# Cross-attention with three score tiles in flight and a new order of its loads, roundings and copies; odd loop with roundings ahead of the sigmoid parts

## The edit

Cross-attention: the scores use three banks (0, 1, 7), three columns of the statistics and three buffers of exponentials (the third lies in memory that another stage uses); the transposes of the exponentials use bank 6 alone. The value tile of the memory goes to bank 5 in the first head too, with its first three chunks before the loop and the rest inside it (V_CHUNKS). The first head's units 10 to 13 are rounded inside the loop (LATE_UNITS), unit 14 ahead of the copies of the head's output and unit 15 behind them, and a small Exp is done before the loop. SyncE issues the samples' key rows of the first head ahead of the value weights, and the value rows ahead of all (first head) or the last two (later heads) of the output units. The head's output is rounded in three parts instead of two (Y_PARTS). Odd loop: unit 14 is rounded ahead of the first Silu, unit 15 ahead of the second.

```diff
+ESLOTS, SLOTS, AHEAD = 3, 3, 3
+O_PARTS = 3
...
+    V_EARLY = 3
+    V_CHUNKS = {4: (3,), 5: (4, 5), 6: (6,), 7: (7,)}
+    LATE_UNITS = {0: 10, 1: 11, 5: 12, 6: 13}
+    Y_PARTS = ((0, 0, 3), (1, 0, 2), (1, 2, 3))
+    K_TURNS = {1: (4,), 2: (5, 6), 3: (7,)}
...
+    def score_bank(t):
+        return c.PS[:, (0, 1, 7)[t % SLOTS], 0:MEM]
+
+    def exps(t):
+        return c.E3[:, :] if t % ESLOTS == 2 else E[:, t % ESLOTS, :]
...
@@ sync @@
-            for u, src in enumerate(srcs):
-                G.load(sp, h * UNITS + u0 + u, u, src)
+            early = 8 if first else 12
+            for u in range(early):
+                G.load(sp, h * UNITS + u0 + u, u, srcs[u])
...
             for b in range(NB):
                 cached(b, "k")
-            for q, src in enumerate(out_units(w["o"], h * HD)):
-                G.load(sp, h * UNITS + u0 + 12 + q, q, src)
+            for u in range(early, 12):
+                G.load(sp, h * UNITS + u0 + u, u, srcs[u])
+            out = out_units(w["o"], h * HD)
+            ahead = 0 if first else 2
+            for q in range(ahead):
+                G.load(sp, h * UNITS + u0 + 12 + q, q, out[q])
             for b in range(NB):
                 cached(b, "v")
+            for q in range(ahead, 4):
+                G.load(sp, h * UNITS + u0 + 12 + q, q, out[q])
...
@@ tensor @@
         def scores(h, t):
-            if t >= 2:
-                pe.wait_ge(exped, number(h) * NT + t - 1)
+            if t >= SLOTS:
+                pe.wait_ge(exped, number(h) * NT + t - SLOTS + 1)
...
         def turn(h, t):
             pe.wait_ge(weighed, number(h) * NT + t + 1)
-            if t >= 2:
-                pe.wait_ge(p_copied, number(h) * NT + t - 1)
+            if t >= 1:
+                pe.wait_ge(p_copied, number(h) * NT + t)
             for a in range(2):
-                mm = pe.transpose(c.PS[:, 6 + t % 2, a * P:(a + 1) * P], E[:, t % 2, a * P:(a + 1) * P], c.ident[:, 0:P])
+                mm = pe.transpose(c.PS[:, 6, a * P:(a + 1) * P], exps(t)[:, a * P:(a + 1) * P], c.ident[:, 0:P])
             mm.then_inc(p_turned, 1)
...
                 memory_tile(h, first, "k")
+                turn_k(h, first)
                 wait_read(pe, h, "q1", first)
-                memory_tile(h, first, "v", range(KD // 2))
-                turn_k(h, first)
-                memory_tile(h, first, "v", range(KD // 2, KD))
+                sample_k(h, 0)
+                sample_k(h, 1)
+                memory_tile(h, first, "v", range(V_EARLY))
...
             scores(h, 0)
             scores(h, 1)
-            if first:
-                wait_read(pe, h, "v", first)
-            sample_k(h, 0)
-            sample_k(h, 1)
+            sample_k(h, 2)
+            scores(h, 2)
+            sample_k(h, 3)
             for t in range(NT):
-                if t == 1 or t == 3:
-                    sample_scores(h, t // 2)
-                if t < NB // 2 - 1:
-                    sample_k(h, 2 * t + 2)
-                    sample_k(h, 2 * t + 3)
-                if not first and t >= NT - KD // 2:
-                    memory_tile(h, first, "v", [t - NT + KD])
-                turn(h, t)
-                if t + 2 < NT:
-                    scores(h, t + 2)
-                if t == S_TURN:
+                if t == 1:
+                    sample_scores(h, 0)
+                for b in K_TURNS.get(t, ()):
+                    sample_k(h, b)
+                if t == 7:
                     pe.wait_ge(s_weighed, number(h) * SETS + SETS)
                     turn_samples(h)
-                if t == NT - 2:
-                    pe.wait_ge(s_copied, number(h) + 1)
-                    sample_o(h, 0)
+                memory_tile(h, first, "v", V_CHUNKS.get(t, ()))
+                turn(h, t)
+                if t + AHEAD < NT:
+                    scores(h, t + AHEAD)
+                if t == 3:
+                    sample_scores(h, 1)
+            pe.wait_ge(s_copied, number(h) + 1)
+            sample_o(h, 0)
             sample_o(h, 1)
...
@@ scalar @@
             keep(h, first, "k")
-            if first:
-                highs(h, (10, 11))
+            store(h, first, "k")
             act.wait_ge(kt_turned, number(h) + 1)
             s.activation(KT[:, :, :], c.PS[:, 7, :].rearrange("p (d m) -> p d m", d=2), ACT.Copy).then_inc(kt_copied, 1)
             if first:
-                keep(h, first, "v")
-                highs(h, range(12, 16))
+                s.activation(c.st[:, 12:13], c.eps[:, 0:1], ACT.Exp)
...
+            exponential(0)
+            exponential(1)
+            scale(0)
             for t in range(NT):
...
                 if t >= 1:
                     copy_turned(t - 1)
+                if t + 2 < NT:
+                    exponential(t + 2)
+                if t == 6:
                     act.wait_ge(s_inverted, number(h) + 1)
                     for m in range(SETS):
                         s.activation(ES[:, m, :], ES[:, m, :], ACT.Copy, scale=SUMS[:, m:m + 1]).then_inc(s_weighed, 1)
+                if t + 1 < NT:
+                    scale(t + 1)
+                if t == 4:
                     act.wait_ge(s_maxed, number(h) + 1)
...
+                if first and t in LATE_UNITS:
+                    highs(h, (LATE_UNITS[t],))
+            act.wait_ge(s_turned, number(h) + 1)
+            s.activation(PM[:, :, :, :].rearrange("p m a n -> p (m a n)"), c.PS[:, 4, :], ACT.Copy).then_inc(s_copied, 1)
+            keep(h, first, "v")
             copy_turned(NT - 1)
-            if not first:
-                keep(h, first, "v")
+            store(h, first, "v")
...
+            if first:
+                highs(h, (14,))
+            for m, (d, q0, q1) in enumerate(Y_PARTS):
+                act.wait_ge(o_done, number(h) * O_PARTS + m + 1)
+                s.activation(parts(c.Yh[:, d, :])[:, q0:q1, :], group(c, d)[:, q0:q1, 0:PART], ACT.Copy).then_inc(y_hi, 1)
+            if first:
+                highs(h, (15,))
...
@@ vector @@
+            sample_k(0)
+            sample_k(1)
             maximum(0)
             maximum(1)
+            sample_k(2)
+            invert(0)
+            maximum(2)
+            sample_k(3)
+            for t in range(NT - 1):
+                invert(t + 1)
+                for b in K_TURNS.get(t, ()):
+                    sample_k(b)
+                if t + AHEAD < NT:
+                    maximum(t + AHEAD)
...
@@ stage_odd, scalar, chunk @@
+            if not final:
+                highs(14)
             act.wait_ge(made, j * MADE + 9)
             s.activation(U[:, HS:HS + TH], U[:, HS:HS + TH], ACT.Silu).then_inc(silu, 1)
             if not final:
-                highs(14)
+                highs(15)
             act.wait_ge(made, j * MADE + 10)
             s.activation(E3[:, :], E3[:, :], ACT.Silu).then_inc(silu, 1)
             if not final:
-                highs(15, 16, 17)
+                highs(16, 17)
```

More of the change, by code:

```diff
@@ L110, in place @@
     c.KV = persistent(c, "a_KV", [P, NB, 2 * HD], F32)
+    c.E3 = persistent(c, "a_E3", [P, MEM], F32)
     c.at = at
@@ L1434, in stage_cross @@
     NT = T // P
-    S_TURN = 5
     w = {m: r[f"w_{m}"][layer] for m in "qkvo"}
@@ L1438, in stage_cross @@
     KTS, MTh, MTl, KN, VN, KT, KV = c.KTS, c.MTh, c.MTl, c.KN, c.VN, c.KT, c.KV
-    NM, SUM = c.st[:, 0:2], c.st[:, 2:4]
+    NM, SUM = c.st[:, 0:SLOTS], c.st[:, SLOTS:2 * SLOTS]
     NMS, SUMS = c.st[:, 6:8], c.st[:, 8:10]
@@ L1460, in tile_group @@
         return (n % 2, 2 + n // 2) if n in range(KD) else (GROUP_FIRST if first else GROUP_LATER)[n]
+    def score_bank(t):
+        return c.PS[:, (0, 1, 7)[t % SLOTS], 0:MEM]
+    def exps(t):
+        return c.E3[:, :] if t % ESLOTS == 2 else E[:, t % ESLOTS, :]
     def memory_banks(n, first):
-        if n == "v" and not first:
+        if n == "v":
             return c.PS[:, 5, :].rearrange("p (a n) -> p a n", a=2)
@@ L1538, in memory_tile @@
             out = memory_banks(n, first)
-            shared = n == "v" and not first
+            shared = n == "v"
             for k in chunks:
@@ L1590, in scores @@
         def scores(h, t):
-            if t >= 2:
-                pe.wait_ge(exped, number(h) * NT + t - 1)
+            if t >= SLOTS:
+                pe.wait_ge(exped, number(h) * NT + t - SLOTS + 1)
             for d in range(2):
-                mm = pe.matmul(c.PS[:, t % 2, 0:MEM], Q[:, d, t * P:(t + 1) * P], KT[:, d, :], start=d == 0, stop=d == 1)
+                mm = pe.matmul(score_bank(t), Q[:, d, t * P:(t + 1) * P], KT[:, d, :], start=d == 0, stop=d == 1)
             mm.then_inc(scored, 1)
@@ L1632, in turned_o @@
                 for a in range(2):
-                    pe.matmul(group(c, d)[:, q, 0:hi - lo], VN[:, a, d * P:(d + 1) * P], PT[:, a, lo:hi],
-                              start=a == 0, stop=a == 1)
+                    mm = pe.matmul(group(c, d)[:, q, 0:hi - lo], VN[:, a, d * P:(d + 1) * P], PT[:, a, lo:hi],
```

(68 more changed lines are left out.)

## What the kernel has to compute

```python
def mem_kv(mem, g, w_k, w_v):
    m = rmsnorm(mem, g)
    k = jnp.einsum('bmd,de->bme', m, w_k).reshape(Bn, N_MEM, N_XHEADS, XHEAD_DIM)   # 256 rows, 4 heads, 256
    v = jnp.einsum('bmd,de->bme', m, w_v).reshape(Bn, N_MEM, N_XHEADS, XHEAD_DIM)
    return k, v

def cross_attend(h, k, v, w_q, w_o):
    q = jnp.einsum('btd,de->bte', h, w_q).reshape(Bn, T, N_XHEADS, XHEAD_DIM)
    s = jnp.einsum('bthd,bmhd->bhtm', q, k) * (XHEAD_DIM ** -0.5)
    p = jax.nn.softmax(s, axis=-1)
    o = jnp.einsum('bhtm,bmhd->bthd', p, v).reshape(Bn, T, N_XHEADS * XHEAD_DIM)
    return jnp.einsum('bte,ed->btd', o, w_o)

def odd_mixer(h, hist_short, w_in, short_w, w_out):
    gb, gc, xv, g = jnp.split(jnp.einsum('btd,de->bte', h, w_in), 4, axis=-1)
    u = gc * xv
    u_full = jnp.concatenate([hist_short, u], axis=1)
    y = gb * causal_dwconv(u_full, short_w) * jax.nn.silu(g)
    return jnp.einsum('bte,ed->btd', y, w_out), u_full[:, -CONV_C_HIST:]

# per layer: x += mixer(rmsnorm(x)); x += cross_attend(rmsnorm(x), k, v, w_q, w_o)
```

## Baseline

| | us |
|---|---|
| median of 3 runs | 2543.7 (2543.23 to 2544.04) |
| the profiled execution's own time | 2544.06 |
| its span in the trace | 2542.3 |
| TensorE matmuls busy | 2374.4 (93%) |
| VectorE busy | 1543.2 (61%) |
| ScalarE busy | 728.0 (29%) |
| GpSimd busy | 1061.5 (42%) |
| mean granted TensorE clock | 0.977 |

### Its profile

One profiled execution on the slowest core, in us unless ns is written; L12 is line 12 of the kernel. 1 busy time (PEld: TensorE's weight loads), 2 busy tenths in 40 slices (PEclk: granted clock), 3 DMA queues, 4 the chain that ended last, 5 costly groups with the idle time before them and its releaser, 6 DMA issues.

```text
span 2542.3 us, 40772 instructions
## 1 busy us (share of the span) xinstructions
PE 2374.4 (93%) x15756; PEld 2275.9 (90%) x15756; DVE 1543.2 (61%) x1843; ACT 728.0 (29%) x1314; POOL 1061.5 (42%) x707
## 2 busy tenths in 40 slices
PE   6999999989899799997899999999999999799997
PEld 6999999989889598886799999999999999598887
DVE  5788989998775222327767676766766555222323
ACT  4222323332234311224422222222222214311224
POOL 4333323212115153455455556566562225153453
PEclk9999999999999899998999999999999999899998
DMA  3222222214231332330122212111214211332331
GB/s 110 57 67 86 68 84 70 78 59 148 73 129 34 112 99 68 119 124 25 39 60 60 67 59 67 59 56 58 67 56 152 88 64 37 109 101 67 119 124 74
DMA packets 232581, 202.87 MB, mean 80 GB/s; under 512 B 11482, under 2 KB 219874, under 8 KB 232466
## 3 DMA queue, kind: packets, MB, share of 16 engines
q1 hardware_dynamic: 220464, 182.77, 22.9%
q10 hardware_dynamic: 12002, 18.50, 2.1%
HBM read 169.55 MB, written 31.67 MB: 79 GB/s over the span
## 4 chain that ended last, share of the span: by engine, by line
PE 40%; issue 14%; POOL 13%; DVE 5%; ACT 2%; DMA 0%; POOLq 0%; ACTq 0%; DVEq 0%
PE PS L267 23%; POOL w_lo L197 8%; PE PS L2091 6%; PE PS L1548 2%; PE PS L1633 2%; PE PS L1594 2%; POOL norm_ACC L343 1%; POOL odd_B L2066 1%; POOL w_raw L2073 1%; POOL w_lo L190 1%; PE PS L1602 1%; ACT a_E L1774 1%; PE PS L1573 1%; DVE a_st L1836 1%; PE PS L2642 0%
## 5 line engine op out<-in xcount | busy, mean ns | idle before, releaser
L190 POOL TENSOR_TENSOR w_lo<-w_raw,w_hi 128x512 fp32r<-128x512 f32 x276 | 416.5, 1514 | 758.1 <-ACT w_hi L184 750.5
L267 PE MATMUL PS<-h_hi,w_hi 128*128 128x364 f32 x1344 | 302.0, 333 | 15.3 <-issue 7.0
L267 PE MATMUL PS<-h_hi,w_lo 128*128 128x364 f32 x1344 | 299.9, 332 | 0.0
L267 PE MATMUL PS<-h_lo,w_hi 128*128 128x364 f32 x1344 | 299.6, 331 | 0.0
L215 POOL TENSOR_TENSOR w_hi<-w_raw,ones 128x512 fp32r<-128x512 f32 x96 | 123.7, 1288 | 343.3 <-PE PS L267 244.7
L197 POOL TENSOR_TENSOR w_lo<-odd_B,w_hi 128x512 fp32r<-128x512 f32 x128 | 181.4, 1417 | 190.8 <-ACT w_hi L2199 190.8
L267 PEld LDWEIGHTS PS<-h_hi,w_hi 128*128 128x128 f32 x1344 | 234.9, 190 | 17.6 <-issue 10.3
L267 PEld LDWEIGHTS PS<-h_hi,w_lo 128*128 128x128 f32 x1344 | 236.4, 190 | 0.0
L267 PEld LDWEIGHTS PS<-h_lo,w_hi 128*128 128x128 f32 x1344 | 236.2, 190 | 0.0
L184 ACT ACTIVATE w_hi<-w_raw 128x512 fp32r<-128x512 f32 x180 | 110.0, 628 | 367.6 <-PE PS L267 266.8
L267 PE MATMUL PS<-y_hi,w_hi 128*128 128x364 f32 x816 | 182.9, 332 | 18.5 <-DVE y_lo L1868 7.2
(11 more groups left out here) (329 smaller groups left out, 5375.3 us busy)
## 6 DMA issues: line engine op xcount, KB each, us to landing
odd_B<-in_w_in_odd SPq DMA_DIRECT2D x96, 256.0 KB, 3.0
w_raw<-in_w_in_even SPq DMA_DIRECT2D x80, 256.0 KB, 3.0
a_KV<-in_cache_mem_k SPq DMA_DIRECT2D x64, 256.0 KB, 4.5
a_KV<-in_cache_mem_v SPq DMA_DIRECT2D x64, 256.0 KB, 4.5
y_scratch<-odd_CV SPq DMA_DIRECT2D x16, 544.0 KB, 2.7
odd_YR<-y_scratch SPq DMA_DIRECT2D x8, 1088.0 KB, 5.6
w_raw<-in_w_out_even SPq DMA_DIRECT2D x32, 256.0 KB, 2.7
w_raw<-in_w_q SPq DMA_DIRECT2D x32, 256.0 KB, 2.8
```

The lines of the kernel that those rows point to most:

```text
L190: c.nc.gpsimd.tensor_tensor(c.Wl[:, slot % SPLIT, :], c.Wraw[:, slot % RAW, :], c.Wh[:, slot % SPLIT, :].bitcast(F32), ALU.subtract).then_ ...
L267: mm = pe.matmul(ps[:, q, 0:PART], w, a[:, q * PART:(q + 1) * PART], start=first and n == 0, stop=last and n == 2)
```

## On the chip

Run time went down by 3.0%.

| | before | after |
|---|---|---|
| median, us | 2543.87 (4 runs, 2543.23 to 2544.75) | 2466.99 (4 runs, 2466.54 to 2470.62) |
| profiled span, us | 2542.3 | 2464.7 |
| mean granted TensorE clock | 0.977 | 0.983 |
| TensorE busy, us | 2374.4 | 2354.6 |

The ratio is 0.9701 (95% interval 0.9688 to 0.9713): 76.9 us faster, where 60 were forecast and 2468 was the lower end of the range.

A forecast was written before the change was run, and what follows sets the result against it. The prediction took TensorE to bound the kernel and summed 32 (first heads) + 16 (later heads) + 2 (first heads' y_lo) + 12 (odd loop) = 62 us, less a little for unforeseen waits: 60 us, so 2484 us, range 2468 to 2506.

The forecast's parts named there:

- their y_lo: First heads, output's low part: making y_lo in parts removes the same 0.9 us wait, together 2 us.
- the 2 us held back for new waits: Whole kernel: sum of 62 us cut to 60 for unforeseen waits, such as the single bank for turned exponentials.
- First heads: Two first heads' softmax loops: roundings moved into and behind the loop, earlier table load; 16 us saved each, 32 in all.
- the allowance of 4 us: First heads: TensorE would now wait briefly for the key copy and rounded value weights, put at 4 us.
- Later heads: Six later heads' softmax loops: three score tiles in flight and y_lo in parts remove some 2.7 us each, 16 us.
- y_lo in parts: Head's output: removes TensorE's 0.9 us wait for y_lo; counted within later heads' 16 us, first heads together 2.
- Odd loop: Odd loop: roundings done before ScalarE's sigmoid parts free them about 2 us sooner, saving 12 of 13.7 us of w_lo waits.
- The way to slower that the prediction named: Eight heads: late output weights, and value-weight units holding ScalarE before the key copy, 9 us each, 2555 us; slower 0.04.

## Review

### Why the prediction was right in direction and 17 us too high in time

The main cause of the measured 76.9 us lies in the first head of each layer, which gave 39.1 us of them. TensorE no longer stands still there (for 9.0 and 8.0 us in one piece) while ScalarE rounds output weights that arrive late and loads its table ahead of the first exponential, and its granted clock no longer falls. Before the change these two heads held 12.5 and 11.4 us of waits for the scaled exponentials, at a granted clock of 0.84. With the old supply put back in the changed kernel (order of loads, roundings and value tile ahead of the loop, no early table load), its two first heads went from 32.8 to 50.7 and 50.5 us, 35.6 us together. Of these, 12.4 are the price of key rows behind value weights. They are no loss of the kernel before, where TensorE did not wait for key rows in its first heads: the changed order turns keys earlier and needs them earlier. The rest of the gain is 1.1 us per head where TensorE waited for y_lo, the low part of the head's output (9.1), 21.0 us in the six later heads, 6.1 us in the stretch of the odd loop and 2.1 us at the start and tail.

The forecast of 60 us missed in several terms that partly cancel. It had the later heads 11.9 us too low, the first heads 7.1 and their y_lo 0.3 too low, and the odd loop 5.9 too high; the 2 us held back for new waits were not lost, and start and tail (2.1 us) had no term.

**First heads: mechanism right, size too small (32 us forecast, 39.1 measured).** The forecast took 27.86 us of TensorE work at a granted clock of 0.80 as 22.3 us of full-clock work and left 4 us for new waits in a 42 us stretch. What was lost was read rightly: from the query copy to the values, 37.38 us at clock 0.84 is 31.4 us of work, and after the change it took 31.08 at 1.00. The step that failed was the allowance of 4 us: the changed stretch has only 1.7 us of idle time in 32.77, of which the longest piece is 1.15 us for the copy of the key tile, and no wait for rounded value weights. The lost clock alone was 6.0 us (37.38 less 31.4), and all of it came back.

**Later heads: the failed step with the largest error (16 us forecast, 27.9 measured with y_lo).** The forecast took TensorE's busy time as work (33.12 of 37.00 us) and only the idle 3.9 us as loss, then expected 2.7 us of it back. A later head gained 3.5 us up to the values and 1.1 behind them, more than all its idle time. Busy time holds loss as well: with the same 321 matmuls in the same stretch it fell from 42.48 to 41.30 us, at clock 1.00 in both kernels, while the idle pieces fell from 8 to 3. The records of matmuls overlap: 128x256 ones start 0.12 us apart, and a single one is 0.28 us long, so each stop adds some 0.16 us to busy time. For five stops that is an estimate of 0.8 us of the 1.2. The weight loads, 36.59 and 36.60 us, show that the work stayed the same. The Trainium skill, page Perfetto Trace Analysis, section Identifying the Most-Contended Engine, says that matmul busy time is no good measure of the distance to the roofline since matmuls are pipelined, and names the share of peak arithmetic (MFU) and the busy share of the weight loads instead. These windows agree: the weight loads' share rose from 0.80 to 0.88 where the matmuls' rose only from 0.93 to 0.99. And nearly all idle time went: 3.0 us became 0.5 up to the values, and the wait for y_lo vanished. With two score tiles instead of three, and scores still issued three ahead, a later head took 1.5 us more, so the third tile is under half of the 3.5 us gained up to the values; the rest is put down to the new order by subtraction alone.

**y_lo in parts: right.** The forecast was that making the low part of the head's output in three parts removes a wait of 0.9 us per head. The wait is gone, and the distance from the values to the next head's query copy fell from 45.58 to 44.42 us. No run had the old parts alone, so that this hunk removed it is argued.

**Odd loop: half of the forecast (12 us forecast, 6.1 measured, 5.5 with this part alone on the old kernel).** The forecast took 12 of the 13.7 us that TensorE waited for w_lo, the low part of a weight unit, as saved. These waits went as forecast, from 13.7 to 1.8 us. The step that failed was to take a removed wait as time saved: TensorE now waits 4.5 us for odd_E, a buffer into which VectorE empties a bank, and 7.4 us net are left. The loop itself, from the first to the sixteenth multiplication of the buffer odd_U (one in each of its 16 chunks), fell from 657.3 to 649.5 us, which is 7.8; 1.7 us of it were lost again outside the loop. Ahead of it the granted clock was 0.87 after and 0.90 before, and it differed as much between traces of kernels with the same odd part. VectorE and GpSimd in one chunk before the change:

```profile
1348.02 0.72 DVE L2519 TENSOR_TENSOR odd_U<-odd_U,r_rows 128x544 f32<-128x544 f32 x1
...
1351.83 1.82 DVE L2526 TENSOR_TENSOR odd_CV<-odd_CV,odd_U 128x544 f32<-128x544 f32 x1
```

```profile
1350.02 1.30 POOL L197 TENSOR_TENSOR w_lo<-odd_B,w_hi 128x512 fp32r<-128x512 f32 x1 [8.14 <-ACT w_hi L2199]
1351.46 1.60 POOL L2066 TENSOR_TENSOR odd_B<-w_raw,odd_B 128x512 f32<-128x512 f32 x1
```

And after it, with the wait of TensorE that follows:

```profile
1355.70 1.45 POOL L200 TENSOR_TENSOR w_lo<-odd_B,w_hi 128x512 fp32r<-128x512 f32 x1 [5.92 <-ACT w_hi L2248]
```

```profile
1355.91 1.82 DVE L2570 TENSOR_TENSOR odd_U<-odd_U,r_rows 128x544 f32<-128x544 f32 x1
...
1358.97 0.72 DVE L2500 TENSOR_TENSOR odd_E<-PS,odd_E 128x544 f32<-128x544 f32 x1
```

```profile
1359.83 0.51 PE L2140 MATMUL PS<-odd_A11h,w_hi 128*128 128x272 f32 x2 [0.42 <-DVE odd_E L2500]
```

GpSimd's subtraction came earlier and now overlaps the multiplication of odd_U, which every later step of VectorE up to odd_E stands behind: it takes 1.82 us instead of 0.72, and TensorE waits 0.4 us for the bank that odd_E frees. Before the change the same 1.1 us fell on odd_CV, where nobody waited. With unit 14 rounded in its old place the multiplication took 0.72 us again and this wait was gone, while the w_lo waits were back at 10.4 us.

**The way to slower that the prediction named did not come; for the value rows it stood the wrong way round.** It said that value rows ahead of output weights make the weights land late, and that value weights behind key rows hold ScalarE ahead of the key copy, 9 us per head. The key copy kept TensorE waiting 1.1 and 0.9 us in the first heads, and no new wait for output weights appeared. It is the old load order that would have cost this: with all output units put ahead of the value rows in the changed kernel, heads lost 7.7 (later) to 11.8 us (first), 69.7 us in all, by value rows that landed late, and it ran at 2533.9 us.

What stays open: how the 23.2 us of the first heads' supply that are not the key rows' divide among roundings, table load, value tile and output units; what the new order of the later heads and the three parts of y_lo bring alone; and the 2.1 us at the start and tail of the program.

### What to carry to other kernels

Where an engine executes in program order, look at what stands ahead of the first instruction of a latency chain: roundings that waited for memory, with a table load behind them, kept TensorE still for 9.0 us in one piece here, though ScalarE was busy for only 29% of the span. To size what TensorE can gain, compare weight-load time and granted clock, not matmul busy time, and then ask of every removed wait which instruction now starts earlier and whom it meets. A new order of instructions can need a new order of loads: in the changed kernel the old place of the output units cost 69.7 us and the old place of the key rows 12.4, where the kernel before had no such wait.

### What the runs showed of the hardware

A VectorE tensor_tensor of 128x544 fp32 with both inputs in SBUF took 0.72 us alone and 1.82 us when it started 0.2 us into a GpSimd tensor_tensor that had 1.24 us to go (1355.70 and 1.45 us against 1355.91): it ended 0.58 us after GpSimd's, as if nearly all of it came afterwards. In the changed kernel 14 of its 16 executions took 1.81 to 1.82 us. The Trainium skill, page SBUF — State Buffer, section Who interferes with whom, says that such a VectorE instruction contends with a GpSimd instruction that reads SBUF, that the shared ports are an exclusive lock, and that the order of issue decides who blocks. The trace agrees: GpSimd was first, and VectorE took 1.10 us longer where GpSimd had 1.24 left.

The granted clock of TensorE was 0.84 over the first head's stretch while it held waits of up to 9.0 us, 0.96 and 0.91 over the two first heads when the key rows' old place put waits of 4.0 and 4.6 us into them, and 1.00 over the same work with no wait above 1.15 us.
